# x sent first, its rows feeding the first K and V products, and the convolution dealt out to the heads

**Profiler page.** The page is one execution under the profiler, slowest core; times in us unless marked ns, Lnnn a source line. Parts: engine busy times, 40 slices in busy tenths (PEclk is TensorE's granted clock), DMA queues, the critical chain, the costliest instruction groups (busy, mean ns, idle before and its releaser), DMA issues.

```text
span 441.4 us, 7630 instructions; the slowest of 8 cores (439.3 to 441.4 us)
## 1 busy us (share of the span) xinstructions
PE 431.2 (98%) x3144; PEld 423.9 (96%) x3144; DVE 243.4 (55%) x446; ACT 174.4 (40%) x292; POOL 7.4 (2%) x32
## 2 busy tenths in 40 slices
PE   6998999999999999999999999999999999999996
PEld 6998999989999999999999999999999999998996
DVE  2545543895844856567476484566647448362221
ACT  2142346443544633732633553463264245331000
POOL 4000000000000000000000000000000000000000
PEclk9899999999999999999999999999999999999999
DMA  7999999966108007105303513820811261166971
GB/s 189 329 325 328 328 328 323 310 187 192 56 6 238 1 7 192 54 7 117 129 8 71 174 48 97 229 69 17 212 72 50 67 184 49 50 202 212 282 222 34
DMA packets 21538, 66.14 MB, mean 150 GB/s; under 512 B 2528, under 2 KB 5856, under 8 KB 21504
## 3 DMA queue, kind: packets, MB, share of 16 engines
q1 hardware_dynamic: 21504, 65.66, 49.8%
HBM read 63.72 MB, written 1.93 MB: 149 GB/s over the span
## 4 chain that ended last, share of the span: by engine, by line
PE 91%; DMA 5%; DVE 2%; issue 1%; ACT 1%; SPq 0%; DVEq 0%; ACTq 0%
PE own_bank L435 36%; PE group L506 14%; PE group L507 14%; PE group L508 14%; PE own_bank L561 4%; PE group L527 4%; DMA w_ring<-in_w_z_c 3%; DMA own_x<-in_x_own 1%; PE group L547 1%; PE group L548 1%; PE group L549 1%; PE group L519 1%; PE group L518 1%; PE group L607 0%; PE group L579 0%
## 5 line engine op out<-in xcount | busy, mean ns | idle before, releaser
L435 PE MATMUL own_bank<-own_x_normed,w_ring 128*128 128x146 f32 (+1 forms) x992 | 128.6, 288 | 1.9 <-ACT small L704 1.0
L435 PEld LDWEIGHTS own_bank<-own_x_normed,w_ring 128*128 128x128 f32 x992 | 125.4, 190 | 2.8 <-issue 2.3
L506 PE MATMUL group<-x_hi,w_kv_hi 128*128 128x352 f32 x384 | 124.5, 324 | 0.0
L507 PE MATMUL group<-x_lo,w_kv_hi 128*128 128x352 f32 x384 | 123.1, 321 | 0.0
L508 PE MATMUL group<-x_hi,w_kv_lo 128*128 128x352 f32 x384 | 123.1, 321 | 0.0
L506 PEld LDWEIGHTS group<-x_hi,w_kv_hi 128*128 128x128 f32 x384 | 72.1, 188 | 0.5 <-issue 0.4
L507 PEld LDWEIGHTS group<-x_lo,w_kv_hi 128*128 128x128 f32 x384 | 72.2, 188 | 0.0
L508 PEld LDWEIGHTS group<-x_hi,w_kv_lo 128*128 128x128 f32 x384 | 72.0, 187 | 0.0
L1020 DVE TENSOR_TENSOR k<-group,x_rstd 128x352 f32<-128x352 f32 x24 | 12.5, 522 | 45.5 <-PE group L508 45.5
L772 ACT ACTIVATE k_squared<-k,constants 128x352 f32<-128x352 f32 x24 | 14.2, 591 | 56.3 <-DVE k L1020 56.3
L782 ACT ACTIVATE v_turned<-v_turned,constants 128x352 f32<-128x352 f32 x24 | 13.3, 585 | 56.5 <-DVE v_turned L1020 56.5
(11 more groups left out here) (144 smaller groups left out, 512.7 us busy)
## 6 DMA issues: line engine op xcount, KB each, us to landing
x<-in_x SPq DMA_DIRECT2D x8, 528.0 KB, 12.7
w_ring<-in_w_C SPq DMA_DIRECT2D x8, 512.0 KB, 12.0
w_ring<-in_w_h SPq DMA_DIRECT2D x8, 512.0 KB, 12.2
w_ring<-in_w_B SPq DMA_DIRECT2D x8, 512.0 KB, 11.9
w_ring<-in_w_z_c SPq DMA_DIRECT2D x8, 512.0 KB, 12.2
w_ring<-in_w_q SPq DMA_DIRECT2D x8, 512.0 KB, 11.5
w_ring<-in_w_k SPq DMA_DIRECT2D x8, 512.0 KB, 8.0
w_ring<-in_w_v SPq DMA_DIRECT2D x8, 512.0 KB, 8.5
```

The source lines that it names most:

```text
L435: mm = pe.matmul(o, raw(key)[:, k * P:(k + 1) * P], r, start=k == 0, stop=k == KC - 1)
L506: pe.matmul(o, wh[:, m % 2, k, :], xh[:, k, cols], start=k == 0, stop=False)
L507: pe.matmul(o, wh[:, m % 2, k, :], xl[:, k, cols], start=False, stop=False)
```

**Old kernel.**

- timed executions: 466.12 and 491.62 us, median 478.87 us
- profiled execution: 443.2 us; its span on the slowest core 441.4 us (cores 439.3 to 441.4)
- busy: PE 431.2 us (98%), VectorE 243.4 (55%), ScalarE 174.4 (40%)
- chain that ended last: PE 91%, DMA 5%, VectorE 2%
- DMA: 66.14 MB, 328 GB/s in most slices up to about 85 us, 150 GB/s over the span

**Reference program.**

```
xn = rmsnorm(x, norm_g)                    # x: 16 meta rows + 1024 prompt rows, D = 1024; samples: 8 x 16 rows
B, C, h, z_c, q, k, v, z_s, g_c, g_s = split(xn @ w_in + b_in)       # ten sections of 1024 columns
q, k = rmsnorm per head of 128 (8 heads)
y_c = silu(z_c) * (B * causal_depthwise_conv3(C * h))
beta = sigmoid(q.k / sqrt(128));  A[t,s] = beta[t,s] * prod_{s<j<t}(1 - beta[t,j])   for s < t
y_s = silu(z_s) * sum_s A[t,s] v_s         # samples see 512 cached keys and their own
m = sigmoid(g_c) * (y_c @ w_conv_o) + sigmoid(g_s) * (y_s @ w_sb_o)
y = x + m @ w_o
returns y, k, v and the last two rows of C * h, for prompt and samples
```

**Patch.** The separate own x is no longer loaded at the start (only before head 6, for the last addition). The constants, the first block of k, x and the first block of v are sent first. The first K and V products go over the eight chunks of x as these land: high products of both, then the means of x, then the low products. Own rows are taken from the wide x, with 144 own columns instead of 146 (146 instead of 148 for C and h, which keep the halo of two rows). The convolution's taps are made for prompt and sample rows apart. Each head's q is projected and normed in the stage before its use, and the conv and gate blocks are given to the heads.

```diff
-OW = OWN + HALO + DS
+OW = OWN + DS
+EARLY = [("q", 0), ("C", 0)], [("h", 0), ("B", 0), ("z_c", 0), ("g_s", 0)], [("g_s", 1)]
+LAST = {0: conv_blocks(1) + [("g_s", 2), ("g_s", 3)], 1: conv_blocks(2) + conv_blocks(3), 2: conv_blocks(4) + conv_blocks(5),
+        3: conv_blocks(6) + conv_blocks(7), 4: merge_blocks(0) + merge_blocks(1), ...}
+        self.own += [("xm", 2), ("xm", 0), ("xm", 1)] + EARLY[0] + [("qm", 0)] + EARLY[1] + EARLY[2]
...
+                sp.dma_start(consts[:, :], d["consts"]).then_inc(consts_in, 16)
+                load(0)
+                load_x(0)
+                load(1)
+                for k in range(1, KC):
+                    load_x(k)
...
+                    for k in range(KC):
+                        pe.wait_ge(x_hi, k + 1)
+                        products(wh, k, xh, start=k == 0)
+                        products(wl, k, xh)
+                    mean_of_x(2)
+                    mean_of_x(0)
+                    for k in range(KC):
+                        pe.wait_ge(x_lo, k + 1)
+                        products(wh, k, xl, stop=k == KC - 1)
+                    mean_of_x(1)
...
-                keys_or_values("K0", 0)
-                gates(GATES_AT_K0)
+                gates(EARLY[0])
                 key_mean(0)
-                keys_or_values("V0", 1)
-                gates(GATES_AT_V0[:2])
+                mean_of_q(0)
+                gates(EARLY[1])
                 turn_v(0)
-                gates(GATES_AT_V0[2:])
+                gates(EARLY[2])
...
-                        gates(gates_between(h))
+                        gates(blocks_between(h))
                         key_mean(h + 1)
+                        mean_of_q(h + 1)
                         keys_or_values(f"V{h + 1}", 2 * h + 3)
-                        gates(gates_last(h))
+                        gates(LAST[h])
...
+                split_hi(0)
+                x_high(0)
+                split_hi(1)
+                x_high(1)
+                square(0)
+                square(1)
+                for k in range(2, KC):
+                    x_high(k)
+                    square(k)
+                for n in (2, 0, 1):
+                    root(...)
+                gates(EARLY[0])
                 keys(0)
                 key_roots(0)
+                q_root(0)
...
+                split_lo(0)
+                lower_x(0)
+                split_lo(1)
+                lower_x(1)
+                add_square(1)
+                for k in range(2, KC):
+                    add_square(k)
+                    lower_x(k)
+                rstd_of_x(1, 2)
+                rstd_of_x(2, 0)
+                norm_own_x()
+                rstd_of_x(3, 1)
                 scale_keys(0)
                 square_parts(0)
-                keys(0, GATES_AT_K0)
+                keys(0, [])
+                gates(EARLY[1][:1])
+                norm_q(0)
+                gates(EARLY[1][1:2])
+                scale_values(0)
                 split_lo(2)
-                scale_values(0)
```

More of the change, by code:

```diff
@@ L52, with conv_blocks, merge_blocks, blocks_first @@
 CONSTS = {"norm_g": KC, "b_in": len(SECTIONS) * KC, "qk_g": 2, "conv_w": KC * TAPS, "state": KC * HALO, "visible": KT}
[L53 to L66, removed]
-SAMPLE_HEADS = {4: 0, 7: 1}
[L69 to L76, removed]
-    return [("g_s", h)] if h in SAMPLE_HEADS else []
[L81 to L89, removed]
+WARM = 13
+SAMPLE_HEADS = {4: 0, 7: 1}
+def conv_blocks(i):
+    return [("C", i), ("h", i), ("B", i), ("z_c", i)]
+def merge_blocks(j):
+    return [("g_c", j), ("co", j)]
+EARLY = [("q", 0), ("C", 0)], [("h", 0), ("B", 0), ("z_c", 0), ("g_s", 0)], [("g_s", 1)]
+LAST = {0: conv_blocks(1) + [("g_s", 2), ("g_s", 3)], 1: conv_blocks(2) + conv_blocks(3), 2: conv_blocks(4) + conv_blocks(5),
+        3: conv_blocks(6) + conv_blocks(7), 4: merge_blocks(0) + merge_blocks(1),
+        5: merge_blocks(2) + merge_blocks(3) + [("g_s", 5)], 6: merge_blocks(4) + merge_blocks(5) + [("g_s", 6)],
+        7: merge_blocks(6) + merge_blocks(7)}
+def blocks_first(h):
+    return [("g_s", h)] if h in SAMPLE_HEADS else []
+def blocks_between(h):
+    return ([("q", h + 1)] if h + 1 < HEADS else []) + [("z_s", h)]
 def key_cols(t):
@@ L108, in __init__ @@
         self.kv = [(x, h) for h in range(HEADS) for x in "kv"]
[L109 to L113, removed]
+        self.own += [("xm", 2), ("xm", 0), ("xm", 1)] + EARLY[0] + [("qm", 0)] + EARLY[1] + EARLY[2]
+        for key, pieces in [("K0", PIECES), ("V0", PIECES), ("ss0", 0), ("VT0", 1)]:
             self.use(key, pieces)
-        first_kv = self.own.index(("B", KC - 1))
-        self.add_own(*GATES_AT_K0, *GATES_AT_V0)
-        self.stream += self.own[:first_kv] + self.kv[0:2] + self.own[first_kv:]
+        self.stream += self.kv[0:2] + EARLY[0] + EARLY[1][:1] + self.kv[2:3] + EARLY[1][1:] + self.kv[3:4] + EARLY[2]
         for h in range(HEADS):
-            before = len(self.own)
-            items = []
+            g = SAMPLE_HEADS.get(h)
+            self.stream.append(("stores", h))
             self.use(f"S{h}", 1)
-            if h in SAMPLE_HEADS:
-                self.use(f"SS{SAMPLE_HEADS[h]}", 1)
-                items += [("ck", 2 * SAMPLE_HEADS[h] + n) for n in range(2)]
+            if g is not None:
+                self.use(f"SS{g}", 1)
+                self.stream += [("ck", 2 * g + n) for n in range(2)]
             if h + 1 < HEADS:
@@ L130, in __init__ @@
                 self.use(f"V{h + 1}", PIECES)
-                items += self.kv[2 * h + 2:2 * h + 4]
-            if h in SAMPLE_HEADS:
-                self.use(f"AS{SAMPLE_HEADS[h]}", 1)
+            if g is not None:
+                self.use(f"AS{g}", 1)
             if h + 1 < HEADS:
                 self.use(f"VT{h + 1}", 1)
[L136 to L147, removed]
+            self.own += blocks_first(h) + blocks_between(h) + [("qm", h + 1)] * (h + 1 < HEADS) + LAST[h] + [("pv", h)]
+            self.stream += blocks_first(h) + blocks_between(h) + self.kv[2 * h + 4:2 * h + 6] + LAST[h]
+            if g is not None:
+                self.use(f"PS{g}", 1)
+                self.use(f"OS{g}", 1)
+                self.stream += [("cv", 2 * g + n) for n in range(2)]
+        last = [(name, j) for name in ("so", "o") for j in range(KC)]
+        self.own += last
+        self.stream += last
         self.loads = [s for s in self.stream if s[0] != "stores"]
@@ L150, in __init__ @@
         self.own_of = {s: n for n, s in enumerate(self.own)}
-    def add_own(self, *blocks):
-        self.own += blocks
+        self.sigs = [b for b in self.own if b[0] in ("z_c", "z_s")]
     def use(self, key, pieces):
@@ L215, in build @@
         keep_s, beta_s = (u[:, :, :].rearrange("p k c -> p (k c)")[:, n * SKEYS:(n + 1) * SKEYS] for n in range(2))
-        xg = x[:, :, :].rearrange("p k c -> p (k c)")[:, 0:KC * XO].rearrange("p (k c) -> p k c", k=KC)
         x_sum = rx
-        qsq, rq, rxo = m1, gs, zs[:, :, :].rearrange("p h c -> p (h c)")[:, 0:XO]
         w_in = [sem(f"w_in{s}") for s in range(SLOTS)]
-        own_x_in = [sem(f"own_x_in{half}") for half in range(2)]
-        consts_in = sem("constants_in")
+        own_x_in, consts_in = sem("own_x_in"), sem("constants_in")
         x_in = [sem(f"x_in{k}") for k in range(KC)]
@@ L342, in store_head, with load_x @@
                     sp.dma_start(d["v_own"][h], v[:, h % 2, at_slot(KT - 1), :]).then_inc(kv_stored[h % 2], 16)
[L344 to L350, removed]
+                def load_x(k):
+                    sp.dma_start(x[:, k, :], d["x"][k]).then_inc(x_in[k], 16)
+                sp.dma_start(consts[:, :], d["consts"]).then_inc(consts_in, 16)
[4 more added lines that the diff above has]
+                    load_x(k)
+                n = 2
+                for item in plan.stream[2:]:
                     if item[0] == "stores":
@@ L354, in _ @@
                             store_head(item[1] - 1)
+                        if item[1] == 6:
+                            sp.dma_start(xr[:, :, :], d["x_own"]).then_inc(own_x_in, 16)
                         continue
@@ L392, in _ @@
                                        pattern=[[-1, P]], channel_multiplier=1).then_inc(made, 1)
[L395 to L400, removed]
                 pool.affine_select(out=mask[:, :], in_=mask[:, :], compare_op=ALU.is_gt,
@@ L452, in keep_warm, with mean_of_x, mean_of_q @@
                         pe.matmul(own_bank[1][:, 0:P], mean_d[:, :], mean_d[:, :], start=True, stop=True)
+                def mean_of_x(n):
+                    key = ("xm", n)
+                    bank_free(key)
+                    pe.wait_ge(x_added, KC - 1)
+                    pe.matmul(own_block(key)[:, 0:PIECE], mean_d[:, :], x_sum[:, n * PIECE:(n + 1) * PIECE],
+                              start=True, stop=True).then_inc(own_full, 1)
+                def mean_of_q(h):
+                    key = ("qm", h)
+                    bank_free(key)
+                    pe.wait_ge(q_sq, h + 1)
```

(111 more changed lines are left out.)

322 lines of the change are left out of this document (120 added, 202 removed).

**Predicted.** TensorE was taken to bound the kernel almost everywhere, losing time only early. The sum 441.4 - 2 - 2 + 13 + 2 gave a 452 us span; the forecast time was 455 us, range 445 to 482.

**After the run.** Run time went up by 2.8%.

The changed kernel is slower: the ratio of its time to that of the kernel before is 1.028, with a 95% interval of 1.026 to 1.031. Its profiled execution took 455.14 us, with a span of 453.4 us on the slowest core (452.2 to 453.4), where the kernel before took 443.2 and 441.4.

The account below looks back on a forecast made before the run.

Parts of the forecast that it names:

- a gain of 2 us at the start: First K and V products: starting about 8 us in, paced by x's split, 14 us idle; gain of 1 to 2 us.
- the missing cover: After the first K: V's products (11 us) no longer stand between it and its mean, leaving TensorE 5 us idle.
- the 2 us for later conv blocks: Conv blocks after the first scores: 2 us more idle on TensorE, added to the span.
- the 443 us that it gives for a VectorE twice as fast: VectorE through first K and first convolution in half the time: 7 us less, early losses gone, 443 us of span.
- 13 us of waiting in this stretch: Before the first scores: TensorE idle 13 us in all, from K's mean, q's mean's bank and the next banks.
- 5 for K's mean: After the first K: TensorE has only q and C (4 us) during ScalarE's passes and VectorE's scaling; 5 us idle.
- 7 for the bank of q's mean: Behind h: B needs this bank, read by VectorE only after refining first K and the first convolution; 7 us idle.
- 1 behind it: At the next banks, before the first scores: TensorE idle 1 us more.
- Two columns fewer: In about 1,280 matmuls at 2.4 GHz: two columns fewer each, a gain of 2 us.

**Why the prediction failed on its base, and which of its steps missed.**

**The base of the time.** The prediction gave 455 us, counted up from the 443.2 us of the profiled execution; the change took that execution to 455.14, a ratio of 1.027 forecast and 1.028 measured. But the time given with the kernel was a median of 478.87 us of two executions, and beside it 455 stands as a gain of 5%, the wrong way, while the chances (0.48 for slower by over 2%) said loss. The step that failed is this base: over all executions the medians came out at 463.99 before and 477.2 after, and the predicted time is 22 us under the latter. Steps of the sum failed too, as told below: a gain of 2 us at the start was a loss of 2.8, the products named as the missing cover had not been one for K's mean, TensorE's half clock was put at nothing, and the 2 us for later conv blocks did not show. A ratio on the time given would have kept the direction. A smaller slip: the sum ends at a span of 452 us, and 455 is 3 more, where the profiled execution took 1.8 more than its span. And the 443 us that it gives for a VectorE twice as fast do not follow from its numbers: 452 less 7 is 445, and it does not say which early losses make up the rest.

**The main cause.** The kernel became 12 us slower because TensorE waits for a chain on two other engines, and runs at half clock behind these waits, between the last of the first K and V products and the first scores; a little is lost ahead of that. Counted at the matmuls' own pace, 31.0 us are lost ahead of the first scores, where 13.7 were before; 14.4 of them fall in the 30.4 us that lie between the first block on own rows and the first scores, a stretch with 16.0 us of work. The chain on VectorE and ScalarE is: scaling, squaring, mean, root and norm of the first K, then the convolution's input, then the read of the PSUM bank of q's mean. K's part of it was hidden before, since the pieces of K ended one after another; now the products run over the rows of x, all pieces end together, and each engine takes its work in the order written: K's first piece was scaled by 44.3 us, but ScalarE squared it only at 45.8, behind C. That order costs, at the same work, is shown three times. With the low products run piece by piece and ScalarE squaring K ahead of q and C, at the same work, the stretch fell from 30 us to 26.4 and 26.7 on the two cores read, and the cores' spans from 452.2 to 453.4 us to 448.1 to 449.5. With q's mean normed ahead of K's it fell to 26.2 to 27.5. With V also scaled earlier it fell to 24.7 on five of six cores, and the kernel took 449.97 us, 5.3 less than the changed kernel. Amount counts beside it: with six of VectorE's operations left out the stretch fell to 27.5 to 28.9 us. No run took away all of the 14.4; with q's mean ahead, these six operations left out and the waits filled, 22.8 us of the stretch were left, and that kernel's whole time could not be read. So one run takes away about half of the 14.4 at once; that the rest is the same chain is read from the waits alone.

**The clock, not foreseen.** The prediction priced 13 us of waiting in this stretch: 5 for K's mean, 7 for the bank of q's mean, 1 behind it. The sum came close to the 14.4 lost by luck: the waits were 3.5 and 4.1 us, 7.6 instead of 12, and the prediction put the clock at nothing. Some 5 of the other 6.8 us came from TensorE's clock, which the trace shows at half behind each of the two waits, so that the block of h took 4.0 us instead of 2.0, and the three blocks behind the second wait 9.0 instead of 6.1. With the waits filled by thrown-away products the clock stayed full, the stretch fell to 28.4 us and the kernel to 453.6: taken alone, the clock cost 2 us. The rest of its slowness only shortened a wait that stood anyway.

**V's products as the cover: wrong as said.** The prediction said that the loss comes since the first V's products no longer stand between K and its mean. They did not stand there before either: in the trace of the kernel before, the last product of K's mean is followed by the first one of V, and V's products, up to 124.3 us, covered the norm, which VectorE ended at 119.6.

```profile
112.67 0.32 PE L519 MATMUL group<-k_lo,one_over_hd 128*128 128x352 f32 x1
112.84 0.32 PE L506 MATMUL group<-x_hi,w_kv_hi 128*128 128x352 f32 x1
```

With V's products put back behind K's mean they covered that norm again, and the stretch, without their 11.5 us, took 26.3 to 28.3 us instead of 30. But the kernel took 463.11 us, 7.8 more, because the split of x then paced half as many products just as slowly: the first own block came only some 2 us earlier, with 11.5 us less work ahead of it. So the missing cover is worth some 2 to 4 us as tried, less than putting V's products back costs; the wait for K's mean stayed as long. V's products behind the block of h, where they would cover more, were not tried.

**The start.** A gain of 1 to 2 us was predicted: first product at 8 us, pace of 2.6 us a chunk, 14 us lost against 15. The old kernel lost 13.7 and not 15. The pace held (VectorE's sums follow each other every 2.41 us), but the first product came at 10.46 us, since ScalarE waited for the first weights until 7.75 and for x until 9.19. So 16.5 us are lost up to the first own block, where the old kernel lost 13.7 in all the time to its first scores: a loss of 2.8.

**The rest.** Two columns fewer were to give 2 us; the matmuls of most blocks went from 0.124 to 0.122 us apart, 2.6 us in 1,280 of them, and work fell by 4.2 in all, of which the other 1.6 were not traced to a kind of work. Conv blocks in the heads were to cost 2; behind the first scores 8.4 us are lost instead of 9.7, so they cost nothing that the count shows. The parts, +2.8 + 14.4 - 1.2 - 4.2, make up the 12 us between the spans but for rounding; the prediction's 11 (-2 at the start, -2 for columns, 13 and 2) was near it with misses of 1 to 5 us that cancel, which is luck and not a right account.

**What to carry to other kernels.**

To start products on whatever has landed, the loop over the contraction goes outside, and then all its outputs end at once: what follows them on other engines, hidden until then, lies bare. The last pass over the contraction can still go output by output: with that, and with ScalarE's order turned for it, the cores' spans fell by some 4 us. Before such a change, list for each in-order queue what stands ahead of the first consumer, and who holds the bank that TensorE needs next. Here moving q's mean and V's scaling ahead in the queues, with no work saved, gave back 5.3 of the 12 us lost. And forecast a ratio on the time that was given, not a time from one profiled execution.

**What the runs showed of the hardware that was not expected.**

In the changed kernel, TensorE's clock was halved for the work that followed waits of 2.1 and 4.1 us on VectorE. Windows from K's mean on (length, each engine's busy us and instructions; the clock is the last but two):

```profile
44.00:48.00 4.00, 1.88 (x14) 1.52 (x12) 1.69 (x4) 2.60 (x7) 0.00 (x0) 1.00 0.74 172
48.00:55.00 7.00, 5.63 (x21) 5.06 (x21) 5.06 (x10) 4.97 (x10) 0.21 (x1) 0.54 0.14 53
55.00:59.00 4.00, 0.67 (x4) 0.42 (x2) 3.72 (x12) 0.00 (x0) 0.00 (x0) 0.93 0.41 131
59.00:66.00 7.00, 6.24 (x27) 6.27 (x28) 3.62 (x11) 1.19 (x3) 0.00 (x0) 0.52 0.01 2
```

It stands at 1.00 during the first wait (44 to 48 us), at 0.54 over the products and the block of h behind it, at 0.93 over the second wait, and at 0.52 over the blocks behind that one; 0.5 is 1.2 GHz of the 2.4. The drop thus falls on the work after the wait. The Trainium skill, on the page "TensorE: Matmul & The Clock Gate", section "HAM oscillation — how this bites in real kernels", tells of this with waits on DMA between groups of matmuls: the group behind such a wait starts at the lower clock. Here the waits were on VectorE, and this trace agrees, with 0.54 and 0.52.

Not every such wait was followed by it. With V's products put back behind K's mean, TensorE waited 2.5 us ahead of B on core 5, and the three blocks behind that wait ran at full clock:

```profile
66.90:73.00 6.10, 6.05 (x49) 6.08 (x50) 4.73 (x11) 2.96 (x7) 0.00 (x0) 1.00 0.07 30
```

Half pace is also passed on: with six operations of VectorE left out, VectorE stood idle for 1.78 us until the block of h, at half clock, was done.
